# An expert search that begins on half its scores and releases eight gathers at a time, in a hybrid block on eight cores

### Which function is being tuned?

```python
mod_lat = silu(c) @ w_ada + b_ada                     # six rows of 1024: shifts, scales, gates
h_lat = rms_norm(x_lat, g_pre_mix) * (1 + sc1) + sh1   # the same for the context
p = h_lat @ w_in                                       # conv value and gate, q, k, v
conv = silu(layer_norm(depthwise_conv31(a * sigmoid(gate)) + conv_b))
na = softmax(q @ k.T * scale + bias) @ v               # 8 heads, 2-D window and all context keys
y = concatenate([conv, na]) @ w_out
x_lat = x_lat + gt1 * rms_norm(y, g_post_mix)
h = rms_norm(x_lat, g_pre_ffn) * (1 + sc2) + sh2
# PEER retrieval: 8 heads, 2 x 128 keys, 16 picks of 16,384 experts for each token and head
s = einsum(h @ w_q, sub_keys)                          # two halves of 128 scores
s1, i1 = top_k(s[..., 0], 16); s2, i2 = top_k(s[..., 1], 16)
top_s, pos = top_k(s1[:, None] + s2[None, :], 16)
idx = (i1 * 128 + i2)[pos]
act = gelu(einsum(h, u_emb[idx])); f = einsum(softmax(top_s) * act, v_emb[idx])
out = x_lat + gt2 * rms_norm(f, g_post_ffn)
```

### Which lines change?

- The first search: the score of half 0 is multiplied in the middle of half 1's query product, VectorE searches half 0 while half 1 is made, and the positions of the eight best candidates are turned into indices before the second eight are looked for. The gathers wait for eight indices, then for the next eight. Later heads are searched as before.
- The `w_ada` pieces: the first two loads stand ahead of weight tiles 6 to 9; `add_mod` 0 to 2 go between the convolution's taps, 3 to 6 around the layer norm, 7 after the first two biased scores. Nine came ahead of the first biased scores, now seven. VectorE sums 14 pieces rather than 13, TensorE the other two rather than three. The row mean of the convolution is taken one projection later.
- Turned probabilities have three buffers rather than two; the first turn comes ahead of the last value projection; ScalarE reads some projections in another order.
- `g_post2` lies in the wide region and is loaded beside `g_post1`; gather 7, whose buffer it shares, waits until it is read.

```diff
+        g_post2 = wide.take(D)
...
-        qkv = region("qkv_reg", CA * KEYS + TT * D_NA + CA * OWN + 3 * KEYS + 2 * TT * P)
+        PROBS = 3
+        qkv = region("qkv_reg", CA * KEYS + TT * D_NA + CA * OWN + 3 * KEYS + PROBS * TT * P)
...
-        MODS_BEFORE_CENTRED = 2
+        MOD_AT_TAP = {18: 0, 21: 1, 24: 2}
...
-        EARLY = KD + 1
-        ROW_SUMS = NADA - 3
+        EARLY = KD
+        ROW_SUMS = NADA - 2
...
             sp.wait_ge(ones_set, 1)
             sp.dma_start(macc[0:1].rearrange("p a n -> p (a n)"), io["b_rows"]).then_inc(brow_in, 16)
-            for m in range(ADAS):
+            for m in range(2):
+                load_mod(m)
+            for i in range(6, 10):
+                load_tile(i)
+            for m in range(2, ADAS):
+                load_mod(m)
                 for i in range(6 + 2 * m, 8 + 2 * m):
                     load_tile(i)
-                load_mod(m)
-
             for i in range(14, 18):
                 load_tile(i)
...
             load_tile(19)
-            for m in range(ADAS, EARLY + ADAS):
+            for m in range(ADAS, KD + 1 + ADAS):
                 load_mod(m)
 
             sp.wait_ge(piece_mm, len(pieces))
             sp.dma_start(g_post1, io["g_rows"][0]).then_inc(grow_in, 16)
+            sp.dma_start(g_post2, io["g_rows"][1]).then_inc(grow_in, 16)
             for k in range(0, KD, 2):
                 sp.dma_start(w_out[:, k:k + 2], io["w_out"][k * P:(k + 2) * P, :].rearrange("(k p) n -> p k n", p=P))\
...
+            for m in range(KD + 1 + ADAS, NADA):
                 load_mod(m)
-                if m == NADA - 2:
+                if m == NADA - 3:
                     load_query_weights(1)
...
                 project(number[("q", t, OWN0)], 1, i, OWN)
-                if t == 1:
+                if t == 2:
                     pe.wait_ge(conv_summed, 1)
                     mean_of(0, mean_mm)
...
                 pe.wait_ge(prob_done, u + 1)
                 if u == 0:
-                    pe.wait_ge(act_read, len(by_act))
+                    pe.wait_ge(act_read, len(by_act) - 1)
                 if u >= 1:
...
                         rows = last_rows(u) if b == TT - 1 else slice(0, P)
                         d0 = (u % (HEADS // 2) if b == TT - 1 else u) * HD
                         last = nc.tensor.matmul(bank(O_BANK)[HD * j:HD * j + HD, cols], v_sb[rows, b, d0:d0 + HD],
-                                                probT[rows, j, b * P:(b + 1) * P], start=(b == 0), stop=(b == TT - 1))
+                                                probT[rows, u % PROBS, b * P:(b + 1) * P], start=(b == 0), stop=(b == TT - 1))
                 last.then_inc(out_mm, 2)
...
                 if k == 0 and h == 0:
                     pe.wait_ge(swished, CC)
+                    pe.wait_ge(act_read, len(by_act))
                 if k == 0 and h == 1:
...
             project_v(CA + 1)
             scores(1)
+            turn_probs(0)
             project_v(CA + 2)
-            turn_probs(0)
             turn_probs(1)
...
+            def first_search():
+
+                pe.wait_ge(wq_in[0], 16)
+                query_terms(0, 0, range(KD)).then_inc(q_mm, 1)
+                query_terms(0, 1, range(KD // 2))
+                pe.wait_ge(keys_in, 16)
+                pe.wait_ge(gate_read, 2)
+                pe.wait_ge(cols_done, 2)
+                key_score(0, 0)
+                query_terms(0, 1, range(KD // 2, KD)).then_inc(q_mm, 1)
+                key_score(0, 1)
...
-            for h in range(3):
+            first_search()
+            tokens_of_h2()
+            for m in range(2, 4):
+                gate_rows(m)
+            for h in range(1, 3):
                 queries(h)
                 key_scores(h)
...
+            swish_conv()
             read_piece(spread)
-            swish_conv()
...
                 copy_probs(2 * g - 2)
                 if g < PAIRS:
                     probs(2 * g)
+                if g == 1:
+                    read_piece(spread + 2)
                 copy_probs(2 * g - 1)
                 if g < PAIRS:
...
-                if n % TOPK == 0:
-                    pool.wait_ge(idx_done, n // TOPK + 1)
+                if n in (0, EIGHT):
+                    pool.wait_ge(idx_done, n // EIGHT + 1)
+                elif n % TOPK == 0:
+                    pool.wait_ge(idx_done, n // TOPK + 2)
                 if n == 0:
                     pool.wait_ge(col_mm, 1)
+                if n == 7:
+                    pool.wait_ge(gate_read, 4)
                 if n == PAIR_BUFS - 1:
                     pool.wait_ge(h2_ps_done, 1)
...
                     split_weights(LO_AT_TAP[tap])
+                if tap in MOD_AT_TAP:
+                    add_mod(MOD_AT_TAP[tap])
             def channel_sum(source):
...
 
             v.wait_ge(conv_done, CC)
             channel_sum(conv)
-            for m in range(MODS_BEFORE_CENTRED):
-                add_mod(m)
-            split_weights(len(tiles) - 1)
+            add_mod(3)
             v.wait_ge(mean_mm, 1)
             nc.vector.tensor_tensor(conv, conv, bank(LN_BANK)[:, 0:OWN].unsqueeze(1).to_broadcast([P, CC, OWN]),
                                     ALU.subtract).then_inc(centred, 1)
-            for m in range(MODS_BEFORE_CENTRED, EARLY):
-                if m == 4:
-                    v.wait_ge(sq_done, 1)
-                    channel_sum(conv_sq)
-                add_mod(m)
+            split_weights(len(tiles) - 1)
+            add_mod(4)
+            v.wait_ge(sq_done, 1)
+            channel_sum(conv_sq)
+            add_mod(5)
             v.wait_ge(cstd_done, 1)
             c.then_wait(v, nc.vector.reciprocal(conv_std[:], conv_std[:]))
             nc.vector.tensor_tensor(conv, conv, conv_std[:].unsqueeze(1).to_broadcast([P, CC, OWN]),
                                     ALU.mult).then_inc(cnormed, 1)
+            add_mod(6)
...
-                    v.wait_ge(grow_in, 16)
-                    v.wait_ge(own_in, 32)
-                nc.vector.tensor_tensor(dst, src, (g_post1 if which == 0 else g_post2[:])[:, cols], ALU.mult).then_inc(gate_read, 1)
+                    v.wait_ge(grow_in, 32)
+                    v.wait_ge(own_in, 16)
+                nc.vector.tensor_tensor(dst, src, (g_post1 if which == 0 else g_post2)[:, cols], ALU.mult).then_inc(gate_read, 1)
...
             biased_scores(0)
             biased_scores(1)
+            add_mod(7)
             normalise(0)
             normalise(1)
...
+            def route_first():
+
+                banks_ = [bank(SC_BANKS[s])[:, 0:PK] for s in range(2)]
+                v.wait_ge(s_mm, 1)
+                c.up(nc.vector.max(best[:, 0, 0:8], banks_[0]))
+                ready()
+                c.up(nc.vector.match_replace(rest[:, 0, :], best[:, 0, 0:8], banks_[0], LOWEST))
+                c.up(nc.vector.max_index(at[:, 0, 0:8], best[:, 0, 0:8], banks_[0]))
+                ready()
+                c.up(nc.vector.max(best[:, 0, 8:16], rest[:, 0, :]))
+                ready()
+                c.up(nc.vector.max_index(at[:, 0, 8:16], best[:, 0, 8:16], rest[:, 0, :]))
+                v.wait_ge(s_mm, 2)
+                c.up(nc.vector.max(best[:, 1, 0:8], banks_[1]))
+                ready()
+                c.up(nc.vector.match_replace(rest[:, 1, :], best[:, 1, 0:8], banks_[1], LOWEST))
+                c.up(nc.vector.max_index(at[:, 1, 0:8], best[:, 1, 0:8], banks_[1]))
+                ready()
+                v.sem_inc(searched, 1)
+                v.sem_inc(s_out, 2)
+                c.up(nc.vector.max(best[:, 1, 8:16], rest[:, 1, :]))
+                candidates()
+                c.up(nc.vector.max_index(at[:, 1, 8:16], best[:, 1, 8:16], rest[:, 1, :]))
+                first_top(0)
+                where_top_eight()
+                for k0 in (0, EIGHT):
+                    if k0:
+                        without_top()
+                        next_top()
+                        where_top()
+                    shifts(k0, EIGHT)
+                    differences(EIGHT)
+                    ranks(EIGHT)
+                    mark(EIGHT)
+                    for s in range(2):
+                        pick(s, EIGHT)
+                    collect(EIGHT)
+                    indices(0, k0, EIGHT)
...
-            for h in range(2):
-                for i in range(TOPK):
-                    route_step(h, i)
-                if h == 0:
-                    for m in range(2, 4):
-                        gate_row(m)
+            route_first()
+            for m in range(2, 4):
+                gate_row(m)
+            for i in range(TOPK):
+                route_step(1, i)
```

More of the change, by code:

```diff
@@ L159, in build @@
         x_own = sb("x_own", D)
-        g_post2 = sb("g_post2_row", D)
         shift2 = sb("shift2", KD)
@@ L208, in build @@
         score = [qkv.take(KEYS) for _ in range(SCORES - 1)]
-        probT = qkv.take(2, TT * P)
+        probT = qkv.take(PROBS, TT * P)
         qkv.at = score_at
@@ L458, in build @@
```

(141 more changed lines are left out.)

### Where does the old version spend its time?

How to read it: one execution, slowest core, us unless ns; L and a number is a source line. 1 busy time by engine, 2 the same in 40 slices (tenths; PEclk the granted TensorE clock), 3 DMA queues, 4 the chain that set the end, 5 groups by cost and what they waited for, 6 DMA issues and landing times.

```text
span 628.2 us, 6013 instructions; the slowest of 8 cores (619.4 to 628.2 us)
## 1 busy us (share of the span) xinstructions
PE 469.3 (75%) x1892; PEld 234.5 (37%) x1892; DVE 372.1 (59%) x997; ACT 168.7 (27%) x402; POOL 124.4 (20%) x139
## 2 busy tenths in 40 slices
PE   2468899997998667677696687687766777577765
PEld 0037655554555642243252343234322222222322
DVE  0059899987864966555655555555555654444434
ACT  1168542235514121311311311221131121111113
POOL 2000000000000333232232232332323232222200
PEclk9997999999999898898897998888979788988888
DMA  8993988397999699999999999999999999999991
GB/s 226 347 312 118 299 275 251 117 318 278 310 323 336 216 297 345 331 343 343 337 334 343 336 328 347 336 340 332 335 346 340 339 341 340 330 340 340 345 339 71
DMA packets 30289, 191.94 MB, mean 306 GB/s; under 512 B 3313, under 2 KB 3569, under 8 KB 9649
## 3 DMA queue, kind: packets, MB, share of 16 engines
q0 software_dynamic: 18432, 134.23, 62.9%
q1 hardware_dynamic: 11826, 57.34, 28.2%
HBM read 191.03 MB, written 0.52 MB: 305 GB/s over the span
## 4 chain that ended last, share of the span: by engine, by line
DMA 54%; PE 18%; DVE 18%; issue 4%; ACT 3%; SPq 2%; POOL 0%; DVEq 0%; ACTq 0%
DMA ada_reg<-in_peer_uv,idx 44%; PE ps L843 10%; DMA wide_reg<-in_w_in_t 5%; DVE conv_reg L1205 5%; DMA wide_reg<-in_peer_uv,idx 4%; DVE macc L1191 2%; PE ps L758 2%; DMA ada_reg<-in_w_ada 2%; DVE wide_reg L1132 2%; DVE wide_reg L1512 1%; DVE wide_reg L1154 1%; PE ps L818 1%; PE ps L610 1%; SPq L497 1%; PE ps L743 1%
## 5 line engine op out<-in xcount | busy, mean ns | idle before, releaser
L1512 DVE CUSTOM_DVE_ANT_0 wide_reg<-wide_reg,ps 128x1024 f32<-128x1024 f32 x63 | 77.0, 1222 | 86.5 <-DMA wide_reg<-in_peer_uv,idx 86.5
L1108 POOL DMA_INDIRECT ada_reg<-in_peer_uv,idx x52 | 48.9, 940 | 310.6 <-DVE idx L1452 207.2
L1512 DVE CUSTOM_DVE_ANT_0 wide_reg<-ada_reg,ps 128x1024 f32<-128x1024 f32 x52 | 63.5, 1221 | 67.6 <-DMA ada_reg<-in_peer_uv,idx 67.4
L1057 ACT ACTIVATE conv_reg<-conv_reg 128x2 f32<-128x2 f32 (+1 forms) x65 | 13.3, 205 | 292.9 <-DVE conv_reg L1512 292.9
L843 PE MATMUL ps<-ada_reg,conv_reg 128*128 128x512 f32 x112 | 60.2, 687 | 32.3 <-ACT conv_reg L1051 30.9
L843 PE MATMUL ps<-wide_reg,conv_reg 128*128 128x512 f32 x120 | 68.4, 719 | 20.2 <-ACT conv_reg L1051 20.2
L1108 POOL DMA_INDIRECT wide_reg<-in_peer_uv,idx x63 | 59.0, 937 | 113.7 <-PE ps L843 112.3
L843 PE MATMUL ps<-wide_reg 128*128 128x512 f32 x132 | 69.7, 677 | 14.7 <-ACT wide_reg L1051 14.7
L610 PE MATMUL ps<-wide_reg 128*128 128x158 bf16 (+2 forms) x480 | 56.7, 281 | 7.1 <-DVE wide_reg L1154 4.2
L843 PE MATMUL ps<-ada_reg,wide_reg 128*128 128x512 f32 x96 | 44.2, 603 | 15.9 <-ACT wide_reg L1051 15.9
L843 PEld LDWEIGHTS ps<-wide_reg 128*128 128x128 f32 x132 | 28.5, 222 | 56.6 <-issue 34.7
(11 more groups left out here) (206 smaller groups left out, 554.9 us busy)
## 6 DMA issues: line engine op xcount, KB each, us to landing
ada_reg<-in_w_ada SPq DMA_DIRECT2D x20, 1024.0 KB, 9.2
wide_reg<-in_w_in_t SPq DMA_DIRECT2D x20, 512.0 KB, 6.7
wide_reg<-in_w_out SPq DMA_DIRECT2D x4, 1024.0 KB, 14.1
qkv_reg<-in_wq_t SPq DMA_DIRECT2D x4, 1024.0 KB, 22.0
slab_reg<-in_xs SPq DMA_DIRECT2D x6, 512.0 KB, 23.1
qkv_reg<-in_w_ada SPq DMA_DIRECT2D x3, 1024.0 KB, 22.4
slab_reg<-in_wq_t SPq DMA_DIRECT2D x3, 1024.0 KB, 13.2
slab_reg<-in_bias SPq DMA_DIRECT2D x5, 288.0 KB, 8.1
```

Of the source, the lines that this page charges most:

```text
L1057: nc.scalar.activation(gelu[:, cols], dots[:, cols], ACT.Gelu_apprx_tanh).then_inc(gelu_done, 1)
L1108: pool.indirect_dma_start(uv_buf[n % PAIR_BUFS], None, io["peer_uv"], bass.IndirectOffsetOnAxis(ap=idx[:, n:n + 1], axis=0)).then_inc(uv_i ...
L1512: nc.vector.tensor_tensor_reduce(prod, uv_buf[n % PAIR_BUFS][:, 0:D], banks(Y_BANKS), 1.0, 0.0, ALU.mult, ALU.add, dots[:, n:n + 1]).then_ ...
```

### How fast was the old version?

| | us |
|---|---|
| time, median of 3 runs | 629.68 (628.04 to 649.7) |
| profiled execution, its own time | 630.0 |
| span of its slowest core (core 5) | 628.2 |
| spans of all cores | 619.4 to 628.2 |
| PE busy | 469.3 (75%) |
| DVE busy | 372.1 (59%) |
| ACT busy | 168.7 (27%) |
| POOL busy | 124.4 (20%) |
| chain that ended last: waits on the gathers into two regions | 44% and 4% of the span |
| moved by DMA | 191.94 MB, of it 134.23 MB by the gathers |

### Faster or slower?

Slower: a run takes 1.4% more time than it did.

The changed kernel took 637.42 us (median of 4 runs, 636.11 to 639.63) against 629.83 us before (4 runs, 628.04 to 649.7). The ratio is 1.0138, interval 1.0114 to 1.0161: slower by 1.1 to 1.6%. One run of before, the one of 649.7 us, was disturbed and is not in the ratio. The profiled execution took 638.37 us, with a span of 636.6 us on its slowest core, core 3.

A forecast was written before the change was run, and what follows sets the result against it. From about 218 us the gathers bound the kernel, DMA 0.99 busy at 337 GB/s. The first gather moves from 212.1 to about 205 us; 6 us of the 7 count: 629.7 less 6 is 623.5 us, between 619.5 and 628.

The forecast's parts named there:

- the dense loads behind attention: Loads issued after attention: said to start about 1.3 us earlier, with the earlier sums pulling some of them forward.
- The strongest way to the other side: Gather stage: earlier gathers only share DMA with query weights, staying at 629 us; or longer convolution delays attention, 631 us.
- The search: First search, up to the first gather: 0.9 us from searching half 0 early, 1.1 and 1.0 us behind; 3.0 us.
- The gain ahead of the search: Before and through attention: 6.7 us of DVE leaves the front; second turn of probabilities 3.3 us earlier, kept through attention.
- The 0.7 us for one piece less in TensorE's sums: TensorE's sums ahead of the search: one piece less lets the columns be ready an estimated 0.7 us earlier.
- The count of DMA time: Around the first gather: 5.8 us of idle DMA, 2 us of start-up staying; 6 us of the 7 counted as won.

### Why was the prediction wrong?

The prediction was 623.5 us, a gain of 6 us; the kernel took 637.42 us, a loss of 7.6.

**The main cause.** All dense loads go through one queue in program order. In it the load of `w_ada` piece 12, which may overwrite its buffer only when sum 8 (VectorE's addition of piece 8, the ninth of them) is done, stands ahead of `w_out`. The change moves sum 8 from ahead of the first biased scores to behind the first pair of attention, and leaves the load where it is. The queue then stood until 164.6 us, `w_out` left at 165.55 us instead of 154.07, TensorE waited 14.0 us for it, and the first gather left at 221.3 us instead of 212.1. From 300 to 400 us both kernels move 338 GB/s, so the end moved with the gathers: the span grew from 628.2 to 636.6 us. Moving that one load behind `w_out` brought 637.4 down to 628.3 us; taking sum 8 ahead of attention, with the load in its place, brought it to 625.2 us; and moving sum 8 alone in the kernel before made 641.0 us of 630.3.

The Trainium skill, in "DMA: Bandwidth & Descriptors", section "Anatomy of one DMA — SWDGE (gpsimd) path", says that DMA engines do not wait on semaphores and that such a wait happens on the issuing sequencer before dispatch. The trace agrees: while SyncE's queue waited for sum 8, the DMA share from 160 to 165 us was 0.00, and the load of piece 12 was issued at 164.24 us, right when the sum ended at 164.21.

**The step that failed** was the sentence that the dense loads behind attention start about 1.3 us earlier. They started 11.5 us later. The queue waits there for two things: the end of the last value projection, which came only 0.4 us earlier (153.2 instead of 153.7 us), and, for piece 12, the end of sum 8, which came at 164.2 us. The prediction counted the sums only as VectorE time that leaves the front of attention, and put the wait for sum 8 at nothing. Where each freed buffer's load stands in the queue was in the diff: nine sums ahead of attention became eight, counting the one between the biased scores and the normalisation, while the loads up to piece 12 (it waits for the ninth) stayed ahead of `w_out`.

**The strongest way to the other side was named wrongly.** The prediction said that gathers would share DMA with query weights, or that a longer convolution would delay attention, at most 631 us. The convolution did take in three sums, but the first two turns of probabilities came 4.7 and 2.8 us earlier. With the search alone changed, the kernel took 627.9 us and DMA was still idle for part of the time around the first gather.

**The search** was sized nearly right: 3.0 us was predicted, 0.9 of it for searching half 0 while half 1 is made and 2.1 for the shorter way behind. In the changed kernel the first maximum came 3.5 instead of 4.4 us after the query product began, which is the 0.9, and from there to the first gather it took 7.9 instead of 9.7 us, 1.8 of the 2.1; alone, the search shortened the way from `w_out`'s issue to the first gather from 58.0 to 55.2 us, and the time by 2.4 us.

**The gain ahead of the search** was right in TensorE's work and wrong in what it is worth. The prediction let the second turn of probabilities come 3.3 us earlier and kept that through attention. The turn came 2.8 us earlier, and with the one load moved the output projection ended at 185.8 us instead of 190.6, on the slowest core of each. But then TensorE waited 4.1 us for the last two pieces of `w_ada`, while DMA had no pause from 155 us on, and the column sums were read at 193.6 us against 194.3 before. A lower clock went with the wait: from that read to the first gather the granted clock was 0.75 and the way took 17.9 us, against 15.3 us at 1.00 in the changed kernel. With that load moved and the old search, the kernel took 630.5 us against 630.2: a gain of nothing. Only with sum 8 ahead of attention, where TensorE waited 0.3 us for its last pieces, is the order worth something: 625.2 us, of which about 2.4 are the search and the remaining 2.7 the order, by subtraction, uncertain by about 2 us by the intervals of the two ratios.

The 0.7 us for one piece less in TensorE's sums came to nothing. From the end of the output projection to the read of the columns it took 3.8 us before (190.52 to 194.30) and 3.8 after (202.23 to 206.00): VectorE reads them right behind the row statistics of `x_own`, which end later than TensorE's sums in both.

**The count of DMA time.** The prediction had 5.8 us of idle DMA around the first gather, of which 2 stay, and 1.3 us of loads that start earlier; that is 5.1 us, and the rest of its 6 had no size of its own. The changed kernel won none of it. The kernel with sum 8 ahead of attention gained 5.1 us, with DMA at 0.95 and 1.01 in the two windows around the first gathers; that the two figures are equal is luck as far as the runs show, since its loads behind attention left no earlier (`w_out` at 154.6 instead of 154.1 us on the slowest core).

### What carries over to other kernels?

When consumers move, walk through each load queue in its program order and write beside every load what frees its buffer and when. A load whose buffer is freed later holds up everything behind it, also loads for other buffers that are long free. A gain upstream of a stage bound by DMA counts only up to the next load that arrives too late, so look at the windows in which the DMA engines have room, and put loads there.

### What did the runs show that was not expected?

- The wait cost more than its length. TensorE did nothing from 163.8 to 177.8 us, and its granted clock fell to 0.50, the lower level, 1.2 GHz: the first group of output matmuls (x4 in the timeline) took 3.75 us, against 1.95 us with the load moved, where TensorE had waited 0.3 us. The Trainium skill, in "TensorE: Matmul & The Clock Gate", section "What's actually happening", says that the default state is throttled and that activity releases it; the trace agrees, with 0.50 in the idle window from 170 to 178 us and 1.00 again from 183 to 190 us.
- A lower clock went with short waits as well. With the load moved, TensorE waited 1.5 to 4.1 us for the last two pieces of `w_ada` on the eight cores. On six of them, among them the four that waited 3.5 us or more, the granted clock from the read of the columns to the first gather was 0.75 to 0.80, and the way took 17.0 to 17.9 us. On the other two, which waited 1.7 and 2.0 us, it was 1.00 and 15.3 us. In the kernel before, without such a wait, it was 1.00 on seven of eight cores. No run held the wait and changed the clock alone, so how much of the loss is the clock's is not shown.
- Moving one sum of 2.35 us behind the first pair of attention, and each later one by a pair, with no more work done, cost 10.7 us (641.0 against 630.3).
- Which cure is chosen matters: the same stall removed by moving the load gave 628.3 us, by moving the sum 625.2 us. The 3.1 us between them are close to what one piece of 1,024 KB takes at 337 GB/s (1.05 MB / 337 GB/s = 3.1 us), but the two kernels also differ in where VectorE spends 2.35 us, in when the later pieces leave, and in the clock that follows TensorE's waits (0.75 against 1.00 on the slowest cores). The difference itself is uncertain by about 2 us, so the equality explains nothing.
